# Expert units of a one-core kernel: the first 36 as 512-column products too, summed by two engines

**Profiler page.** One profiled execution on the slowest core, in us unless ns is written; L12 is line 12 of the kernel. 1 busy time (PEld: TensorE's weight loads), 2 busy tenths in 40 slices (PEclk: granted clock), 3 DMA queues, 4 the chain that ended last, 5 costly groups with the idle time before them and its releaser, 6 DMA issues.

```text
span 1747.3 us, 31716 instructions
## 1 busy us (share of the span) xinstructions
PE 1724.5 (99%) x10478; PEld 1507.1 (86%) x10478; DVE 1330.6 (76%) x2460; ACT 956.8 (55%) x1397; POOL 442.3 (25%) x209
## 2 busy tenths in 40 slices
PE   9999999999999999999999999999999999999997
PEld 7899988897989999899999888888888778779996
DVE  6677596876537699389999788888888787677777
ACT  5576587544556544577777643333333666344444
POOL 5156753301561388800000000000000000013333
PEclk9999999999999999999999999999999999999999
DMA  6744453577355477855555687776767783445553
GB/s 222 244 170 142 169 170 121 188 247 277 123 179 173 128 231 230 233 175 180 177 178 173 208 266 242 241 240 240 240 240 240 279 267 123 158 172 188 183 184 116
DMA packets 123130, 347.67 MB, mean 199 GB/s; under 512 B 13936, under 2 KB 46832, under 8 KB 122800
## 3 DMA queue, kind: packets, MB, share of 16 engines
q1 hardware_dynamic: 121536, 339.52, 58.7%
q0 software_dynamic: 1520, 7.21, 1.2%
HBM read 328.84 MB, written 17.83 MB: 198 GB/s over the span
## 4 chain that ended last, share of the span: by engine, by line
PE 92%; DVE 2%; DMA 2%; ACT 1%; POOL 1%; issue 1%; DVEq 0%; SPq 0%; POOLq 0%; ACTq 0%
PE banks L963 90%; DMA weight_ring<-in_stream 2%; PE banks L974 2%; POOL weight_rest L871 1%; ACT weight_high L1811 1%; DVE weight_rest L2503 0%; ACT arena L1811 0%; DMA residual<-in_x 0%; ACT scratch L1811 0%; DVE arena L3386 0%; DVE residual L3326 0%; DVE scratch L3341 0%; DVE arena L2543 0%; DVE arena L2544 0%; DVE arena L2682 0%
## 5 line engine op out<-in xcount | busy, mean ns | idle before, releaser
L1811 ACT ACTIVATE weight_high<-weight_ring 128x1024 fp32r<-128x1024 f32 x448 | 472.5, 1056 | 454.5 <-PE banks L963 336.0
L2503 DVE TENSOR_TENSOR weight_rest<-weight_ring,weight_high 128x1024 fp32r<-128x1024 f32 x300 | 367.4, 1226 | 120.4 <-ACT weight_high L1811 109.2
L871 POOL TENSOR_TENSOR weight_rest<-weight_ring,weight_high 128x1024 fp32r<-128x1024 f32 (+1 forms) x148 | 363.3, 2461 | 281.7 <-ACT weight_high L1811 184.9
L963 PE MATMUL banks<-a_high_and_rest,weight_high 128*128 128x256 f32 (+1 forms) x1568 | 298.8, 338 | 0.3 <-ACT small L1811 0.3
L963 PEld LDWEIGHTS banks<-a_high_and_rest,weight_high 128*128 128x128 f32 x1568 | 235.4, 190 | 24.6 <-issue 1.0
L963 PE MATMUL banks<-weight_high,gated_rest 128*128 128x512 f32 x512 | 199.2, 389 | 0.0
L963 PE MATMUL banks<-weight_high,gated_high 128*128 128x512 f32 x512 | 199.2, 389 | 0.0
L1811 ACT ACTIVATE arena<-banks 128x512 f32<-128x512 f32 (+4 forms) x223 | 146.4, 680 | 53.2 <-PE banks L963 38.6
L963 PE MATMUL banks<-x_high,weight_high 128*128 128x256 f32 (+1 forms) x680 | 168.6, 286 | 0.1
L963 PE MATMUL banks<-x_rest,weight_high 128*128 128x256 f32 (+1 forms) x680 | 166.5, 283 | 0.0
L963 PE MATMUL banks<-a_high_and_rest,weight_rest 128*128 128x256 f32 x1152 | 160.8, 282 | 0.7 <-POOL weight_rest L871 0.7
(11 more groups left out here) (371 smaller groups left out, 3037.2 us busy)
## 6 DMA issues: line engine op xcount, KB each, us to landing
weight_ring<-in_stream SPq DMA_DIRECT2D x512, 512.0 KB, 3.5
arena<-in_stream SPq DMA_DIRECT2D x66, 512.0 KB, 3.2
unit_spill<-small SPq DMA_DIRECT2D x128, 128.0 KB, 3.6
column_onehots<-unit_spill SPq DMA_DIRECT2D x128, 128.0 KB, 3.2
residual<-in_x SPq DMA_DIRECT2D x2, 512.0 KB, 3.9
arena<-in_mem POOLq DMA_DIRECT2D x2, 512.0 KB, 5.3
arena<-in_ctx POOLq DMA_DIRECT2D x2, 512.0 KB, 8.3
arena<-in_keys POOLq DMA_DIRECT2D x1, 1024.0 KB, 5.0
```

The lines of the kernel that those rows point to most:

```text
L871: nc.gpsimd.tensor_tensor(used_columns(e, w_lo[:, e % 2, :]), used_columns(e, raw(e)[0]), used_columns(e, w_hi[:, e % 2, :]), ALU.subtract ...
L963: return nc.tensor.matmul(out, lhsT, rhs, start=start, stop=stop, skip_group_check=True)
L1811: return nc.scalar.activation(out, in_, f, **kw)
L2503: tt(w_lo[:, e % 2, :], raw(e)[0], w_hi[:, e % 2, :], ALU.subtract).then_inc(S[ready], 1)
```

**Old kernel.**

| what | value |
|---|---|
| median of 3 runs | 1748.24 us (1745.65 to 1748.51) |
| the profiled execution's own time | 1749.12 us |
| span in the profile | 1747.3 us |
| TensorE busy, share of the span | 1724.5 us, 99% |
| VectorE, ScalarE, GpSimd busy | 1330.6, 956.8, 442.3 us |
| TensorE busy in 640 to 668 us | 28.00 of 28 us, granted clock 1.00 |
| VectorE, ScalarE, GpSimd busy in 640 to 668 us | 27.66, 13.32, 23.39 of 28 us |
| key search on VectorE | from 585.24 us to about 697 us |

**Task.**

```python
def peer_ffn(a, w_q, sub_keys, u_tab, v_tab):
    ...
    s = jnp.einsum('nhpd,hpkd->nhpk', qry, sub_keys).astype(jnp.float32)
    s_top, i_top = lax.top_k(s, PEER_TOPK)
    cand = (s_top[:, :, 0, :, None] + s_top[:, :, 1, None, :]).reshape(n, PEER_HEADS, PEER_TOPK * PEER_TOPK)
    sc, ci = lax.top_k(cand, PEER_TOPK)
    ...
        u = u_tab[eb]
        act = jax.nn.gelu(jnp.einsum('td,tkd->tk', xb, u).astype(jnp.float32), approximate=False)
```

**Modification.** All 52 early units become 512-column products. For each of them ScalarE copies one half of the bank to SBUF (`unit_part`), and VectorE adds the other half to it in place (`add_unit_part`), in the midst of the key search: `units_meanwhile` counts columns of search work and puts in one addition for every 2304. ScalarE then makes the Gelu of the sum, one unit later in its program, and that Gelu frees the bank. The two banks stay as they are. By the counts in the code, 45 of the 52 additions are placed inside the search.

```diff
-U_EARLY, U_EXP, U_GATED = 52, 36, 64
+U_EARLY, U_EXP, U_GATED = 52, 44, 64
...
+WORK_PER_UNIT, WORK_AHEAD = 2304, 8192
...
-            with pe.Fori(0, U_EXP // 4) as i:
-                for j in range(4):
-                    units(j, ("u1", j), i)
-            with pe.Fori(U_EXP // 4, U_EARLY // 4) as i:
+            with pe.Fori(0, U_EARLY // 4) as i:
                 for j in range(4):
                     units_by_halves(j, ("u1", j), i)
...
-            def unit_out(job, slot, turn):
-
-                free(func(UNITS[:, slot, :], arrived(act, job, turn)[:, 0:T], ACT.Gelu), job)
+            def unit_part(slot, turn):
+
+                func(UNITS[:, slot, :], arrived(act, ("u1", slot), turn)[:, T:2 * T], ACT.Copy).then_inc(S["units_copied"], 1)
...
             for j in range(4):
-                unit_out(("u1", j), j, None)
                 split_high(U0 + j + 2)
+                unit_part(j, None)
+                if j:
+                    summed_unit_out(j - 1, ("u1", j - 1), j - 1)
             with act.Fori(1, U_EXP // 4) as i:
                 for j in range(4):
+                    split_high(U0 + j + 2, i, 4)
                     act.wait_ge(h_out[j], i * 16)
-                    unit_out(("u1", j), j, i)
-                    split_high(U0 + j + 2, i, 4)
-            for a in range(U_EXP, U_EARLY):
-                split_high(U0 + a + 2)
-                summed_unit_out(a, ("u1", a % 4), a % 4)
-                if a == U_EXP + 1:
+                    unit_part(j, i)
+                    summed_unit_out(j - 1, ("u1", (j - 1) % 4), (j - 1) % 4, i)
+            for a in range(U_EXP, U_EARLY + 1):
+                if a < U_EARLY:
+                    split_high(U0 + a + 2)
+                    act.wait_ge(h_out[a % 4], a // 4 * 16)
+                    unit_part(a % 4, a // 4)
+                summed_unit_out(a - 1, ("u1", (a - 1) % 4), (a - 1) % 4)
+                if a == U_EXP + 2:
...
+            def add_unit_part(a):
+
+                b = arrived(dve, ("u1", a % 4), a // 4)
+                dve.wait_ge(S["units_copied"], a + 1)
+                u = UNITS[:, a % 4, :]
+                tt(u, u, b[:, 0:T], ALU.add).then_inc(S["halves_added"], 1)
+
+            units_added, work_done = [0], [-WORK_AHEAD]
+
+            def units_meanwhile(work):
+
+                work_done[0] += work
+                while work_done[0] >= WORK_PER_UNIT:
+                    work_done[0] -= WORK_PER_UNIT
+                    a = units_added[0]
+                    add_unit_part(a)
+                    units_added[0] = a + 1
...
-            for a in range(U_EXP, U_EARLY):
-                add_halves(a, ("u1", a % 4), a // 4)
-                if a == U_EXP + 2:
+            for a in range(units_added[0], U_EARLY):
+                add_unit_part(a)
+                if a == U_EXP + 4:
```

More of the change, by code:

```diff
@@ L548, in build @@
             y_ready mem_v merged_ready cl_ready cprob gate_sc gate_exp idx_ready onehot_ready
-            p_ready silu_c ctx_abs ctx_l ctx_nk ctx_f ctx_k ctx_kd rope_arg rope_sin g_abs halves_added g_l g_nk g_logf
+            p_ready silu_c ctx_abs ctx_l units_copied ctx_f ctx_k ctx_kd rope_arg rope_sin g_abs halves_added g_l gates_negative g_logf
             g_k g_kd g_H z_made dve_columns forget_exp o_root v_ms v_root rows_used v_ready
@@ L1442, in _ @@
                     filled(ins, ("ce", d, t))
[L1444 to L1448, removed]
             def units_by_halves(a, job, turn):
@@ L2199, in _ @@
                 if n == 8:
-                    act.wait_ge(S["ctx_nk"], 1)
+                    act.wait_ge(S["gates_negative"], 1)
                 if n in (8, 9):
@@ L2208, in _ @@
                     evacuate(("ce", d, t), CEX[:, t, d * 512:(d + 1) * 512], f=ACT.Exp)
-            def unit_out(job, slot, turn):
-                free(func(UNITS[:, slot, :], arrived(act, job, turn)[:, 0:T], ACT.Gelu), job)
+            def unit_part(slot, turn):
+                func(UNITS[:, slot, :], arrived(act, ("u1", slot), turn)[:, T:2 * T], ACT.Copy).then_inc(S["units_copied"], 1)
             def summed_unit_out(a, job, slot, turn=None):
                 i_ = 0 if turn is None else turn
-                act.wait_ge(S["halves_added"], i_ * 4 + (a - U_EXP + 1))
+                act.wait_ge(S["halves_added"], i_ * 4 + (a + 1))
                 free(func(UNITS[:, slot, :], UNITS[:, slot, :], ACT.Gelu), job)
             for j in range(4):
-                unit_out(("u1", j), j, None)
                 split_high(U0 + j + 2)
+                unit_part(j, None)
+                if j:
+                    summed_unit_out(j - 1, ("u1", j - 1), j - 1)
             with act.Fori(1, U_EXP // 4) as i:
                 for j in range(4):
+                    split_high(U0 + j + 2, i, 4)
                     act.wait_ge(h_out[j], i * 16)
-                    unit_out(("u1", j), j, i)
-                    split_high(U0 + j + 2, i, 4)
-            for a in range(U_EXP, U_EARLY):
-                split_high(U0 + a + 2)
-                summed_unit_out(a, ("u1", a % 4), a % 4)
-                if a == U_EXP + 1:
+                    unit_part(j, i)
[7 more added lines that the diff above has]
+                if a == U_EXP + 2:
                     for t in range(TT):
@@ L2347, in _ @@
                 if m in (22, 23):
-                    act.wait_ge(S["g_nk"], m - 21)
+                    act.wait_ge(S["gates_negative"], 1 + m - 21)
                     func(K2[:, m - 22, :], K2[:, m - 22, :], ACT.Exp, scale=-1.0).then_inc(S["g_k"], 1)
@@ L2917, in _, with sum_halves, add_halves @@
             peer_rests(0, 2)
+            def sum_halves(b, slot):
+                V.tensor_reduce(UNITS[:, slot, :], b.rearrange("p (x t) -> p t x", x=2), AX.X,
+                                ALU.add).then_inc(S["halves_added"], 1)
+            def add_halves(a, job, turn):
+                dve.wait_ge(h_out[a % 4], a // 4 * 16)
+                sum_halves(arrived(dve, job, turn), a % 4)
+            def add_unit_part(a):
[11 more added lines that the diff above has]
+                    units_added[0] = a + 1
             def top16(groups, src, work, val, idx):
+                wide = src(0).shape[1]
                 for g in groups:
                     ins = V.max(val(g)[:, 0:8], src(g))
+                    units_meanwhile(wide + 64)
                 step(ins)
@@ L2927, in top16 @@
                                           imm_value=TAKEN)
+                    units_meanwhile(2 * wide + 448)
                 step(ins)
@@ L2933, in top16 @@
                     ins = V.max_index(idx(g)[:, 8:16], val(g)[:, 8:16], work(g))
+                    units_meanwhile(wide + 224)
                 step(ins)
@@ L2950, in best_pairs @@
                         bc(pairs(TOPV)[:, :, 1, :], 2, PTOP), ALU.add))
+                units_meanwhile(2304)
                 top16(range(PH), lambda g: CAND[:, g, :], lambda g: CAND2[:, g, :], lambda g: SCV[:, g, :],
@@ L2958, in best_pairs @@
                 step(cp(PLACES, ciau))
+                units_meanwhile(1024)
                 oh4 = OH.rearrange("p (h k j) -> p h k j", h=PH, k=PTOP)
@@ L2962, in best_pairs @@
                     step(tt(oh3, bc(PLACES[:, x, :], 2, PTOP), bc(C("iota16"), 1, P), ALU.is_equal))
+                    units_meanwhile(2048)
                     step(tt(oh4, oh4, bc(NUMBERS[:, :, x, :], 2, PTOP), ALU.mult))
+                    units_meanwhile(2048)
                     step(V.tensor_reduce(EAB[:, t, x, :], oh3, AX.X, ALU.add))
+                    units_meanwhile(2048)
             def gate_scores(t):
@@ L2989, in _ @@
                     freed(dve, ("cp", b, t))
-            gate_logs(CPJ[:, :, 0:1024], CLF, CKK, ("ctx_abs", "ctx_l", "ctx_nk", "ctx_f"), 2,
+            gate_logs(CPJ[:, :, 0:1024], CLF, CKK, ("ctx_abs", "ctx_l", "gates_negative", "ctx_f"), 2,
                       lambda step: peer_rests((2, 8)[step], (8, 9)[step]))
@@ L3188, in _ @@
                 dve.wait_ge(S["g_l"], t + 1)
-                signal(stt(K2[:, t, :], gate[:, t, :], 0.0, LF[:, t, :], ALU.max, ALU.add), "g_nk")
+                signal(stt(K2[:, t, :], gate[:, t, :], 0.0, LF[:, t, :], ALU.max, ALU.add), "gates_negative")
             for t in range(TT):
                 in2_rests(21 + t, 22 + t)
-                dve.wait_ge(S["g_nk"], t + 1)
+                dve.wait_ge(S["gates_negative"], 1 + t + 1)
                 signal(stt(LF[:, t, :], gate[:, t, :], 0.0, LF[:, t, :], ALU.min, ALU.subtract), "g_logf")
```

**Effect.** The edit cost 3.4% of the run time.

The changed kernel takes 1806.37 us (median of 3 runs, 1804.83 to 1808.62) against 1748.24 us before: 1.034 times as long, 95% interval 1.0326 to 1.0354, or 58 us more. The profiled execution took 1804.83 us, its span is 1803.0 us.

What follows compares the result with a forecast made beforehand. TensorE was taken to bound the stage; 57 us of bank stalls less 3.2 us saved by wide products made 54 us more, near 1802 us, 8 times in 10 between 1789 and 1815 us.

Steps and rivals of the forecast that it cites:

- That TensorE sets the pace and that wide products save little: Early units: TensorE bounds the stage, busy every microsecond of 640 to 668; 36 units times 0.09 us save 3.2 us.
- What the Gelu stands behind: On ScalarE, the bank-freeing Gelu of a-1 stands behind a copy of 0.39 us that waits for unit a's end.
- The size of the stall: TensorE's wait before an early unit: 1.14 to 1.29 us, less where ScalarE's records overlap; about 1.15 us taken.
- How often: All but the first two of the 52 early units meet the stall: 50 times about 1.15 is 57 us.
- That VectorE adds nothing: Additions in the search: stretches of about 2.4 us plus 0.4 us stay under 3.9 us a unit, adding no time.
- the stretched search: VectorE's key search beside the early units: its 112 us become some 170, hidden beside the units.
- That nothing comes back later: Later stages keep their length, as TensorE is 99% busy over the span, with no gap to win time back.

**Why the prediction was right.**

The main cause of the 58 us is the place of one instruction in ScalarE's order. The first 52 units take turns in two PSUM banks. In the changed kernel the bank of unit a-1 is given back by its Gelu, and ScalarE reaches that Gelu only after it has made the high part of unit a+2, which must wait until the wide products of unit a have read its buffer, and has copied the half of unit a, for which unit a must be complete. So TensorE, which needs the bank for unit a+1 at the end of unit a, waits each time. With the Gelu put ahead of the copy alone the kernel took 1792.38 us. With the Gelu put ahead of both, and nothing else changed, the kernel took 1750.58 us; with the bank given back by VectorE's addition instead of the Gelu it took 1747.17 us, against 1806.37 us as changed and 1747.63 us for the kernel before beside them.

The forecast was 54 us more, near 1802 us; 58 us came. Of the 4 us between them, 2.8 are two table loads that the sum did not have. Point by point:

- That TensorE sets the pace and that wide products save little. The forecast took 3.2 us for 36 units, from 2.88 and 2.79 us a unit. The traces after show the same 2.79 us wherever nothing waits (in the kernel whose bank the addition gives back, 701.01 to 703.80). In the whole time the 3.2 us do not show even without the stall: that kernel is at 0.9992 of the one before (0.9983 to 1.0002). Its stage takes 149.4 us (592.94 to 742.33) against 150.3; three late additions, about 1.0 us each (714.02 to 715.99 instead of 0.95 us), stand against the saving.
- What the Gelu stands behind. The forecast said a copy that waits for the end of unit a, and took as its start either that end (0.20 us after the next unit is due) or the end of the high part ahead of it (0.35 us). The trace shows the second: the high part ends 0.39 us after the unit is due, and the copy starts 0.96 us after the high part does (650.69 and 651.65), in the changed kernel as in the one whose bank the addition gives back (711.51 and 712.48). Its 0.29 us is later than the 0.20 us at which ScalarE saw a unit end in the kernel before, so the end of unit a is not what holds the copy, and in blaming the copy the forecast named the lesser part: with only the copy taken from ahead of the Gelu 14.0 us are won, and 45 us remain against the kernel whose bank the addition gives back.
- The size of the stall. Forecast were 1.14 to 1.29 us from plain sums, about 1.15 taken; measured are 1.18 us: 1.09 us from the time a unit is due to its start (0.29 until the copy begins, 0.27 until the Gelu begins, 0.40 for the Gelu, 0.13 until the product), and 0.09 us because the eight wide products that follow a wait need 1.93 us (648.48 to 650.41) and not 1.84 (712.18 to 714.02 in the kernel with the bank given back by the addition). The forecast left out this restart. It said that overlapping records of ScalarE would make the stall less, without a size: the Gelu begins 0.27 us after the copy, not the 0.39 us of the sum. The two nearly cancel, so that 1.15 came so near is in part luck.
- How often. It was said to meet 50 units, and TensorE waits 50 times for the Gelu in the trace of the stage. Two of the 50 waits are longer, with a table load of ScalarE of 1.28 us ahead of the Gelu, once at the first Gelu and once after the exponentials of the gates. These 2.8 us weren't in the sum. Together: 48 times 1.18, twice 2.6, less 36 times 0.09, is 58.6 us; the kernel before had a wait of 0.46 us at the gates and one of 0.7 us for GpSimd, and less these it is 57.4 us. The stage of the first 52 units takes 207.5 us against 150.3, 57.2 us longer.
- That VectorE adds nothing. Right as to the time: it waits 68.9 us for ScalarE's copies in that stage, and no addition stands among the waits of TensorE. But the stretch of search between two additions, forecast at about 2.4 us and under the pace of a unit, is at times two pieces long: additions start at 755.55 and 760.53, 5.0 us apart where a unit takes 3.97. The Gelu that needs the second one starts only at 763.27, so the slack of the slowed units took it up; at the pace of 2.79 us such a stretch cost TensorE 1.0 us. The forecast of some 170 us for the stretched search was too low: it runs from 585.0 to 772.4 us, 187 us, of which 45 units of 3.97 us make 179. Nothing hangs on it.
- That nothing comes back later. Right in the main: the spans differ by 55.7 us, the stage by 57.2. The 1.5 us between them are not explained by any run; one more wait for ScalarE, 0.56 us at 801.25, stands right behind the stage.

Where every engine has time to spare and all wait for each other, as here, the order in which one of them works is the place to look. The timeline of the changed kernel around the second table load, first TensorE's rows:

```profile
781.63 1.11 PE L964 MATMUL banks<-a_high_and_rest,weight_rest 128*128 128x256 f32 x8
785.08 2.11 PE L964 MATMUL banks<-a_high_and_rest,weight_high 128*128 128x512 f32 x8 [2.34 <-ACT small L1803]
```

and ScalarE's rows of the same stretch:

```profile
782.84 0.38 ACT L1803 ACTIVATE small<-banks 128x256 f32<-128x256 f32 x1
783.24 1.28 ACT L1803 ACT_TABLE_LOAD   x1
784.53 0.42 ACT L1803 ACTIVATE small<-small 128x256 f32<-128x256 f32 x1
```

The unit due at 782.58 starts at 785.08: 2.50 us late where 1.09 is the rule, and the 1.4 us more are the table load of 1.28 us and the overlap of the copy and the Gelu that it takes away. The Trainium skill, "ScalarE: Activation LUTs", section "What ACT_TABLE_LOAD costs", states about 1283 ns for the load, and the trace agrees with its 1.28 us. The section adds a drain of about 1380 ns for 2.66 us a switch; here the copy ahead ends at 783.22, the load starts at 783.24 and the Gelu at 784.53, so no such drain shows.

**What to carry to other kernels.**

With two banks in rotation, the instruction that gives one back must not stand behind anything that waits for the unit being formed, on any engine's queue. That is not only what reads its bank: here it was above all the high part, which waits for a buffer that the products of that unit still read, and with the Gelu ahead of the copy but behind the high part the kernel still took 1792.38 us. So list, for each engine, what stands ahead of the release, and ask of each what it waits for. Give a bank back with its last reader, not with the last step of the work on its contents. And when additions are strewn into another engine's work, the longest piece between two of them sets the delay, not the mean: two pieces of 2.3 us in a row were enough to outrun a unit of 2.79 us.

**What the hardware showed unexpectedly.**

- A wait costs TensorE more than its length. After one, the first weight load comes 0.01 us ahead of the first product (652.44 and 652.45); where nothing waits, in the kernel whose bank the addition gives back, it comes 0.11 us ahead (712.07 and 712.18), beside the products of the unit before. The eight wide products take 0.09 us longer after a wait (1.93 us and 1.84). Over 50 units that is 4.5 us.
- The granted clock stays at 1.00, the 2.4 GHz level, through the whole stage, though TensorE pauses 0.9 us in every 3.97 and is busy for only 76% of it (30.41 of 40 us). The Trainium skill, "TensorE: Matmul & The Clock Gate", section "A second HAM failure mode: psum-queue depth-cycling", tells of a bf16 kernel that cycles through PSUM banks, in which frequent short pauses between groups of matmuls made the clock go down and up. The trace here doesn't show that: the loss is the waits and the 0.09 us behind each.
